# VectorE's order in the heads of the second mixer: the small tile of sample scores first, the turned sample rows ahead of the prompt's reciprocal

**Profiler page.** One profiled execution on the slowest core, in us unless ns is written; L12 is line 12 of the kernel. 1 busy time (PEld: TensorE's weight loads), 2 busy tenths in 40 slices (PEclk: granted clock), 3 DMA queues, 4 the chain that ended last, 5 costly groups with the idle time before them and its releaser, 6 DMA issues.

```text
span 2089.9 us, 24152 instructions
## 1 busy us (share of the span) xinstructions
PE 1846.5 (88%) x9666; PEld 1356.6 (65%) x9666; DVE 750.7 (36%) x1632; ACT 412.1 (20%) x641; POOL 180.8 (9%) x274
## 2 busy tenths in 40 slices
PE   5999999997979996899979899999999997987983
PEld 2777777765758884676644654646546775875863
DVE  1244344443142112454564444453553004211114
ACT  3222233331031111311131120311201003011111
POOL 0000000000011111000003012020030001021100
PEclk9999999997979998899989999999999997888995
DMA  8334444453138997211117218054082212668913
GB/s 332 137 137 142 142 142 140 140 190 117 62 107 274 336 315 264 95 41 40 51 45 274 109 59 303 21 212 160 25 299 86 70 62 83 226 239 315 320 72 136
DMA packets 93986, 330.18 MB, mean 158 GB/s; under 512 B 15504, under 2 KB 15504, under 8 KB 93120
## 3 DMA queue, kind: packets, MB, share of 16 engines
q1 hardware_dynamic: 63648, 234.13, 32.3%
q0 software_dynamic: 30240, 94.67, 12.2%
HBM read 275.49 MB, written 70.03 MB: 165 GB/s over the span
## 4 chain that ended last, share of the span: by engine, by line
PE 73%; DVE 12%; DMA 7%; ACT 3%; issue 3%; POOL 1%; DVEq 0%; POOLq 0%; SPq 0%; ACTq 0%
PE ps L558 28%; PE ps L853 11%; PE ps L859 5%; PE ps L659 4%; PE ps L570 3%; DMA arena<-h_rows,idx 2%; PE ps L580 2%; PE ps L1139 2%; PE ps L676 2%; PE ps L865 2%; DMA out_mc_s<-ring 2%; DMA ring<-in_c 1%; PE ps L1112 1%; PE ps L617 1%; PE ps L1095 1%
## 5 line engine op out<-in xcount | busy, mean ns | idle before, releaser
L558 PE MATMUL ps<-hT,ring 128*128 128x288 f32 x1792 | 467.5, 423 | 35.6 <-ACT hT L1204 11.2
L558 PEld LDWEIGHTS ps<-hT,ring 128*128 128x128 f32 x1792 | 353.7, 199 | 143.0 <-DVE xT L2104 14.0
L853 PEld LDWEIGHTS ps<-arena,ring 128*128 128x128 f32 x2048 | 244.2, 199 | 21.1 <-issue 14.4
L853 PE MATMUL ps<-arena,ring 128*128 128x128 f32 x2048 | 245.3, 283 | 6.6 <-DVE arena L1789 5.3
L558 PE MATMUL ps<-arena,ring 128*128 128x288 f32 x768 | 191.0, 413 | 3.8 <-DVE arena L2171 3.8
L558 PEld LDWEIGHTS ps<-arena,ring 128*128 128x128 f32 x768 | 148.5, 194 | 45.9 <-DVE arena L2171 4.2
L1796 DVE TENSOR_TENSOR arena<-ps,arena 128x128 f32<-128x128 f32 x64 | 18.6, 291 | 288.7 <-ACT arena L1310 288.7
L859 PE MATMUL ps<-ring,arena 128*128 128x512 f32 x256 | 115.9, 597 | 0.0
L659 PE MATMUL ps<-ring,hT 128*128 128x128 f32 (+1 forms) x640 | 77.9, 284 | 1.0 <-DVE arena L1632 1.0
L659 PEld LDWEIGHTS ps<-ring,hT 128*128 128x128 f32 (+1 forms) x640 | 76.2, 191 | 2.9 <-DVE arena L1632 1.9
L859 PEld LDWEIGHTS ps<-ring,arena 128*128 128x128 f32 x256 | 46.9, 193 | 47.5 <-issue 47.5
(11 more groups left out here) (405 smaller groups left out, 2313.8 us busy)
## 6 DMA issues: line engine op xcount, KB each, us to landing
ring<-in_wstream SPq DMA_DIRECT2D x376, 512.0 KB, 5.1
ring<-in_c SPq DMA_DIRECT2D x32, 512.0 KB, 6.7
arena<-in_c SPq DMA_DIRECT2D x32, 512.0 KB, 6.8
out_mc_s<-arena POOLq DMA_DIRECT2D x64, 256.0 KB, 5.3
out_mc_s<-ring POOLq DMA_DIRECT2D x64, 256.0 KB, 6.5
arena<-y_rows POOLq DMA_DIRECT2D x8, 1024.0 KB, 8.3
arena<-in_hg POOLq DMA_DIRECT2D x8, 512.0 KB, 4.0
out_hg_s<-arena POOLq DMA_DIRECT2D x8, 512.0 KB, 2.9
```

The lines of the kernel that those rows point to most:

```text
L558: mm = pe.matmul(ps[:, 2 * p + half, 0:TH], ring[:, r, c * P:(c + 1) * P], rhs(k)[:, TH * half:TH * (half + 1)], start=(k == 0), stop=(k = ...
L853: mm = pe.matmul(ps[:, n // 2, P * (n % 2):P * (n % 2 + 1)], w[:, P * c:P * (c + 1)], rows[:, c, :], start=(c == 0), stop=(c == DC - 1))
```

**Timings so far.**

| what | before |
|---|---|
| median of 3 runs | 2088.66 us (2088.17 to 2096.98) |
| the profiled execution's own time, span | 2091.45 us, 2089.9 us |
| PE, PEld, DVE, ACT, POOL busy | 88%, 65%, 36%, 20%, 9% of the span |
| chain that ended last, by engine | PE 73%, DVE 12%, DMA 7%, ACT 3%, issue 3% |
| granted TensorE clock, mean | 0.923 of full |
| the reciprocal L2139, 128x512 | x4, 3.35 us each |
| the samples' scores L2104, 64x64 | x4, 0.22 us each |
| the turned rows L2141, 128x256 | x4, 0.42 us each |

**Task.**

```python
def mlstm_chunk_scan(q, k, v, ig, lf, C0, n0, m0):
    ...
        W = jnp.exp(Dm - m_t[..., None])
        S = jnp.einsum('bhtk,bhsk->bhts', qc, kc) * W
        num = w_c[..., None] * jnp.einsum('bhtk,bhkv->bhtv', qc, C) + jnp.einsum('bhts,bhsv->bhtv', S, vc)
        den = w_c * jnp.einsum('bhtk,bhk->bht', qc, n) + jnp.sum(S, axis=-1)
        hc = num / jnp.maximum(jnp.abs(den), jnp.exp(-m_t))[..., None]
        ...
        C_new = wL_c[..., None, None] * C + jnp.einsum('bhs,bhsk,bhsv->bhkv', wL, kc, vc)
```

**Modification.** In each head VectorE now multiplies the samples' scores (j = 4) ahead of the four prompt blocks, after one wait for all five exponentials of ScalarE; and it takes the turned sample rows out of PSUM ahead of the prompt's reciprocal. The operations are the same.

```diff
                 dve.wait_ge(s["s_full"].sem, h + 1)
-                for j in range(TJ):
-                    dve.wait_ge(s["w_exp"].sem, 5 * h + j + 1)
+                dve.wait_ge(s["w_exp"].sem, 5 * h + 5)
+                for j in (4, 0, 1, 2, 3):
                     if j < 4:
                         Pj = mx[f"P{j}"]
                         V.link(dve, tt(Pj, ps[:, 4 + j, 0:TP - P * j], Pj, ALU.mult))
...
                 V.link(dve, tt(rd[:, 0:TP], rd[:, 0:TP], mx["emn"][:, 0:TP], ALU.max))
-                V.link(dve, dve.reciprocal(rd[:, 0:TP], rd[:, 0:TP]))
                 dve.wait_ge(s["turned_s"].sem, h + 1)
                 pair_free[p_loop].on(tt(ml["q"][:, :, TP:T], shaped(ps[:, 2 * p_loop, 0:256], HT, 64),
                                         rd[:, TP:T].unsqueeze(1).broadcast_to([P, HT, 64]), ALU.mult))
+                V.link(dve, dve.reciprocal(rd[:, 0:TP], rd[:, 0:TP]))
                 n += 1
```

**Outcome.** Run time went down by 1.1%.

The kernel after the change takes 2065.24 us (median of 6 runs, 2059.39 to 2073.09) beside 2088.41 us (6 runs, 2082.07 to 2096.98) for the one before: a ratio of 0.9892, 95% interval 0.9874 to 0.991, or 23 us less. The profiled execution took 2073.09 us, the slowest of the six, with a span of 2071.5 us, 18.4 us under the span before.

The account below looks back on a forecast made before the run. In the second mixer's heads TensorE was taken to set the pace, but for its waits on VectorE and DMA. First wait 10.1, second wait 7 and clock 5 summed to 22 us less, giving 2066.5 us, range 2058 to 2077.

Parts of the forecast that it names:

- The first wait: Before each head's first gate tile: TensorE's wait for VectorE's read of the samples' scores nearly all goes, saving 10.1 us.
- The second wait: Before each head's second gate tile: the wait for VectorE's read of turned rows shrinks, saving 7 us in all.
- The clock: Both gate tiles in each head run faster without the gaps ahead of them; 5 us counted of a possible 14.
- The state loop as a sink: The state loop, held by DMA, eats the first gain, leaving 7 us and 2081.5 us; any result within 0.5% got 0.06.

**Why the prediction was right, and which of its terms were off.**

The cause of the gain: twice in each head TensorE stood idle in front of a gate tile, because VectorE, which works in program order, did longer work first and only then read the bank that the tile writes. The reorder took 10.6 us off the stretch with the first wait, the one on the samples' scores, and 7.1 us off the stretch with the second, the one on the turned rows, over four heads; and the first gate tile, which no longer follows a gap, got its full clock back, another 6.3 us. VectorE did no less work: it was busy 750.7 us before and 750.6 us after. The measured gain is 23 us, 2088.41 to 2065.24 us; the forecast was 2066.5 us. That it came within 1.3 us is partly luck: in the profiled execution the three terms gave 24.0 us where 22 were forecast, the state loops took 3.6 of them back, and medians and single executions differ by several us.

- **The first wait.** Forecast: 10.1 us come back, since the 0.22 us read would end before the sample rows of v do. Right: after the change TensorE shows no wait there, the read ends 0.4 to 1.5 us ahead of the sample rows, and the stretch is 10.6 us shorter. With the order of the scores changed alone the kernel took 2068.03 us beside 2086.98 us; there two heads kept 0.61 and 0.26 us of the wait, so the read is ahead by little.
- **The second wait.** Forecast: 7 us, as 0.55 us of each wait stays for the read itself. Right in what stays, 0.59 us, but the 7 us came out by two errors against each other. The forecast took the second head's wait of 2.36 us for all four, while the other three were 2.71 us: the waits fell from 10.5 to 2.3 us, by 8.2. And 1.0 us went back to the matmuls ahead of this wait, more of which ran at the low clock than before, so 7.1 us came off the stretch. With the turned rows taken first alone the kernel took 2079.63 us beside 2086.98 us. The reciprocal, moved behind the read, hides under the second gate tile.
- **The clock.** Forecast: 5 us out of 14, from both gate tiles together. This term was mis-sized at each place: the first tile gave 6.3 us by itself (9.4 to 9.7 us before, 8.0 after), the second gave nothing (40.8 us in sum before, 41.2 after; each tile 9.79 to 10.79 us before, 9.71 to 10.78 after). At the first, the sample rows of v ahead of the gap took 1.92 us in both kernels, and behind it the granted clock was 0.50 (the 1.2 GHz level, of 2.4) in the first 2.7 us of the tile; without the gap it stayed at 1.00. At the second, the clock fell after the change in three heads of four while TensorE was still at work on the small matmuls of the turned rows, ahead of the wait: in the second head a pair of 0.41 us took 0.53 and the next 0.62 us for 0.39, and the stretch behind stood at 0.50. Before, that was so in one head; in the other three the small matmuls kept their 0.39 us to the end and the clock fell within the wait of 2.71 us. So with most of the wait gone the clock fell all the same. The forecast had named the small matmuls as a reason to count only part of the clock; that they are what brings the clock down was not tested by itself, only that taking most of the wait away doesn't give the clock back.
- **The state loop as a sink.** Forecast: DMA, saturated in the loop at 391 GB/s, might eat the first gain and leave 2081.5 us, at small odds. It didn't. From the loop's first matmul to the start of its seventh sequence the traces show 30.34 to 30.35 us in every head of the kernel before and of the changed one alike: the chain of stores and loads starts with the loop and moves with it. Nor did DMA hold TensorE there: in the 15 us of the second head's loop that moved 391 GB/s TensorE was busy for 14.70 us. With one more 3.35 us reciprocal in front of the samples' scores, which makes the first wait 13.4 us longer over four heads, the time grew by 14.2 us (2101.18 us).
- **What stayed open.** The loops of the profiled execution after the change took 157.2 us in sum, against 153.6 before, 152.9 with the scores' order changed alone and 155.1 with the turned rows taken first alone. The difference lies behind the start of the seventh sequence, where TensorE waits on the last halves of states, and where the clock fell in three of the four loops after and one of four before (a group of four 128x512 matmuls took 1.5 to 1.7 us instead of 1.05). It fell in one of four with the scores' order changed alone, and in three of four with the turned rows alone. So the earlier start of the loop isn't likely its cause, but each is one execution: whether the 3.6 us belong to this execution or to the change is not settled.

The Trainium skill, "TensorE: Matmul & The Clock Gate", section "What's actually happening", says that a clock gate sets the matrix array's rate by how busy the engine has been recently. The trace agrees at the first gate tile: 0.50 behind a gap of 1.96 us, 1.00 with no gap. At the second the clock fell in three heads of four before TensorE stopped.

**What to carry to other kernels.**

Where an engine that is not the bottleneck hands buffers back, list what each of its operations releases and who waits for it; a short read that frees a bank goes ahead of long work whose result is wanted later (here a 0.22 us read stood behind four prompt blocks, and a 0.42 us read behind a 3.35 us reciprocal). Price such a wait by TensorE's idle time in every head, not in one. Count the low clock of the matmuls behind it as a separate term that may come to nothing: where matmuls of 512 columns ran up to the gap, it came back whole (6.3 us over four tiles); where small matmuls did, it didn't, though in three of four heads the clock had been full up to the gap. A full DMA stage behind the wait took nothing of the gain here: it began with the work that moved, and kept its 30.34 us. Compare such a stage's length from its own start in both traces.

The Trainium skill, "Trainium Architecture — The Big Picture", section "Inside one NeuronCore", says that each engine has an instruction stream of its own and that they meet only at semaphores. This case shows what follows: the same instructions on every engine, in another order on one, gave 23 us of 2088.

**What the runs showed of the hardware.**

- The length of the gap made little difference to the low clock behind it, once there was one: the second head's gate tile took 9.44 us behind 1.96 us of idle time and 9.49 us behind 5.36 us, the first head's 9.72 us behind 3.10 and 10.07 us behind 6.49. It took 8.03 us behind none, and 8.03 us in the third head behind 0.61 us, with the scores' order changed alone.
- The clock can fall with no idle time right ahead of it: in the run of turned rows, pairs of 32-column and 64-column matmuls (0.39 to 0.43 us each), it fell to 0.50 before TensorE stopped, in the second head before the change and in the first three after it.
